# Softmax outputs with features on partitions: values as matmul weights, turned probabilities moving, copied inverses turned to scale them

## The edit

- In the output matmuls of the windowed ("swa") and banded ("ca") prompt units the operands change places: 64 columns of values are the weights, and the turned probabilities move, 384 columns at a time in the windowed units and 128 in the banded ones. The two heads of a pair go to the lower and the upper 64 partitions of the result, which has features on partitions.
- The inverse sums lie along the frames on partitions. VectorE copies each of them 64 times over along the free axis (`inverse_columns`, in the tile SP), TensorE turns this tile with three or two transposes (`repeats`), and ScalarE copies it back from PSUM (`take_repeat`). VectorE scales the result with it elementwise.
- The `mix` jobs keep only the three retention tiles of each block and are placed ahead of the outputs of the last unit. ScalarE and VectorE split the windowed and banded outputs into high and low parts straight from SBUF, in five parts that the first output product waits for at its tiles 3 and 6.
- The output projection takes PSUM banks 4 to 7 in place of 0 to 3, and the job list begins at another bank.

```diff
...
+OUT_BANK = 4
...
             return [({"swa": "swa out", "ca": "ca out", "ca sample": "cas out"}[kind], i)]
+        def repeat_jobs(unit):
+            return [("repeat", *unit)] if unit[0] in ("swa", "ca") else []
         ATT_UNITS = [("ca sample", 0), ("ca", 0), ("ca sample", 1), ("swa", 1), ("ca sample", 2), ("swa", 2), ("ca sample", 3),
...
                     job(k, "act" if u[0] == "swa sample" else "dve")
+            for u in ATT_UNITS[n + 1:n + 2]:
+                for k in repeat_jobs(u):
+                    job(k, "act")
+            if n == len(ATT_UNITS) - 1:
+                for b in range(BLOCKS):
+                    job(("mix", b), "dve")
             for u in ATT_UNITS[max(n, 0):n + 1]:
...
                 job(("cas back",), "dve")
-        MIX_JOBS = [(b, a) for a in range(2) for b in range(BLOCKS if a == 0 else SAMPLE)]
-        for b, a in MIX_JOBS:
-            job(("mix", b, a), "dve")
+        MIXED_PARTS = [("swa", 0), ("swa", 1), ("sample", 0), ("ca", 0), ("ca", 1)]
+        REPEATED = [u for u in ATT_UNITS if repeat_jobs(u)]
         order = {k: n for n, k in enumerate(jobs)}
-        FIRST_BANK = -len(jobs) % 8
+        FIRST_BANK = (OUT_BANK - len(jobs)) % 8
         att_done = signal("att_done", jobs)
...
         out_act = signal("out_act", [k for k in jobs if taker[k] == "act"])
-        mixed_hi = signal("mixed_hi", ["sample"] + MIX_JOBS)
-        mixed_sample_lo = signal("mixed_sample_lo", ["sample"])
+        mixed_hi = signal("mixed_hi", list(range(BLOCKS)) + MIXED_PARTS)
+        mixed_lo = signal("mixed_lo", MIXED_PARTS)
         RET_STEPS = [[("scores", 0)]]
...
             return SM[0:rows, ATT_UNITS.index(u) % 4, ("shift", "sum", "sink", "den", "inv").index(what), 0:n]
+        def repeated(u):
+            return SP[:, REPEATED.index(u) % 3, :, :]
+        def inverse_columns(u, n):
+            return heads(repeated(u)[:, 0:n // 2, :])
+        def mixed_part(x, part):
+            kind, pair = part
+            if kind == "sample":
+                return mixed_cols(x, SAMPLE, 3, 5)
+            first, n = (3, G_SWA) if kind == "swa" else (3 + G_SWA, H_CA // 2)
+            start = block_start(2 * pair)
+            return x[:, first:first + n, start:start + 2 * P].rearrange("p s (b n) -> p s b n", b=2)
+        def mixed_source(part):
+            kind, pair = part
+            if kind == "sample":
+                return MS[:, :, :]
+            first, n = (SWA_OUT, G_SWA) if kind == "swa" else (CA_OUT, H_CA // 2)
+            return T[:, 2 * pair:2 * pair + 2, first:first + n, :].rearrange("p b s n -> p s b n")
         def spread(ap, shape):
...
                     out_act.done(nc.scalar.activation(dst, src, ACT.Copy), k)
+            def take_repeat(l, u):
+                for k in repeat_jobs(u):
+                    n = G_SWA if u[0] == "swa" else H_CA // 2
+                    att_done.wait(act, l, k)
+                    out_act.done(nc.scalar.activation(repeated(u)[:, 0:n, :], bank(k, P * n)
+                                                      .rearrange("p (s n) -> p s n", s=n), ACT.Copy), k)
             act.dma_start(GAIN[:, :, :, :], gains).then_inc(gain_loaded, 16)
...
                         exps(l, ATT_UNITS[n + 2])
+                    take_repeat(l, u)
                     if n == OUT_WEIGHTS:
...
                             hi(l, OUT_UNIT + m)
-                out_dve.wait(act, l, out_jobs(ATT_UNITS[-1])[-1])
-                mixed_hi.done(nc.scalar.activation(mixed_cols(XNH, SAMPLE, 3, 5), MS[:, :, :],
-                                                   ACT.Copy), "sample")
-                for b, a in MIX_JOBS:
-                    att_done.wait(act, l, ("mix", b, a))
-                    n = 4 if b < SAMPLE else 3
-                    src = bank(("mix", b, a), n * P).rearrange("p (t n) -> p t n", t=n)
-                    mixed_hi.done(nc.scalar.activation(mixed_cols(XNH, b, 4 * a, n), src, ACT.Copy),
-                                  (b, a))
+                for b in range(BLOCKS):
+                    att_done.wait(act, l, ("mix", b))
+                    src = bank(("mix", b), 3 * P).rearrange("p (t n) -> p t n", t=3)
+                    mixed_hi.done(nc.scalar.activation(mixed_cols(XNH, b, 0, 3), src, ACT.Copy), b)
+                att_done.wait(act, l, out_jobs(ATT_UNITS[-1])[-1])
+                for part in MIXED_PARTS:
+                    if part[0] != "sample":
+                        out_dve.wait(act, l, out_jobs((part[0], 1 if part[0] == "ca" else 0))[0])
+                    mixed_hi.done(nc.scalar.activation(mixed_part(XNH, part), mixed_source(part), ACT.Copy), part)
                 act.wait_ge(state_stored, 16 * (l + 1))
...
             def finish_probs(l, u):
+                def repeat_inverse(u, n, sums):
+                    inverted.done(nc.vector.reciprocal(small(u, "inv", n), sums), u)
+                    inverted.wait(dve, l, u)
+                    inverse.done(nc.vector.tensor_copy(inverse_columns(u, n), spread(small(u, "inv", n), [P, n, HEAD_DIM])), u)
                 kind, i = u
...
                     exp_done.wait(dve, l, (u, EXPS[kind] - 1))
+                if u in REPEATED[3:]:
+                    out_dve.wait(dve, l, out_jobs(REPEATED[REPEATED.index(u) - 3])[0])
                 if kind == "swa":
...
                     denominator.wait(dve, l, u)
-                    inverse.done(nc.vector.reciprocal(small(u, "inv", 6), small(u, "den", 6)), u)
+                    repeat_inverse(u, 6, small(u, "den", 6))
                 elif kind == "ca":
-                    inverse.done(nc.vector.reciprocal(small(u, "inv", 4), small(u, "sum", 4)), u)
+                    repeat_inverse(u, 4, small(u, "sum", 4))
                 elif kind == "swa sample":
...
                         slot = SWA_OUT if kind == "swa" else CA_OUT
-                        inverse.wait(dve, l, u)
+                        out_act.wait(dve, l, repeat_jobs(u)[0])
                         take(l, k, nc.vector.tensor_tensor(
-                            heads(T[:, i, slot:slot + n // 2, :]), bank(k, n * 64).rearrange("p (h d) -> p h d", h=n),
-                            spread(small(u, "inv", n), [P, n, HEAD_DIM]), ALU.mult))
+                            T[:, i, slot:slot + n // 2, :], bank(k, n * 64).rearrange("p (s n) -> p s n", n=P),
+                            repeated(u)[:, 0:n // 2, :], ALU.mult))
                     elif kind == "swa sample":
...
                             finish_probs(l, v)
+                    if n == len(ATT_UNITS) - 1:
+                        for b in range(BLOCKS):
+                            mixed_hi.wait(dve, l, b)
+                            src = bank(("mix", b), 3 * P).rearrange("p (t n) -> p t n", t=3)
+                            take(l, ("mix", b), nc.vector.tensor_tensor(mixed_cols(XNL, b, 0, 3), src,
+                                                                        mixed_cols(XNH, b, 0, 3).bitcast(F32), ALU.subtract))
                     take_out(l, u)
...
                         take(l, ("cas back",), last)
-                mixed_hi.wait(dve, l, "sample")
-                mixed_sample_lo.done(nc.vector.tensor_tensor(mixed_cols(XNL, SAMPLE, 3, 5), MS[:, :, :],
-                                                             mixed_cols(XNH, SAMPLE, 3, 5).bitcast(F32), ALU.subtract),
-                                     "sample")
-                for b, a in MIX_JOBS:
-                    key, n = ("mix", b, a), 4 if b < SAMPLE else 3
-                    mixed_hi.wait(dve, l, (b, a))
-                    src = bank(key, n * P).rearrange("p (t n) -> p t n", t=n)
-                    take(l, key, nc.vector.tensor_tensor(mixed_cols(XNL, b, 4 * a, n), src,
-                                                         mixed_cols(XNH, b, 4 * a, n).bitcast(F32), ALU.subtract))
+                for part in MIXED_PARTS:
+                    mixed_hi.wait(dve, l, part)
+                    mixed_lo.done(nc.vector.tensor_tensor(mixed_part(XNL, part), mixed_source(part),
+                                                          mixed_part(XNH, part).bitcast(F32), ALU.subtract), part)
                 for m in range(KT):
                     product_wait(dve, l, OUT_UNIT + m)
-                    b = 2 * (m % 2)
+                    b = OUT_BANK + 2 * (m % 2)
                     nc.vector.tensor_tensor(halves(X[:, m, :]), PSUM[:, b:b + 2, 0:HALF], halves(X[:, m, :]), ALU.add)\
...
                     att_done.done(last, key)
+            def repeats(l, u):
+                for key in repeat_jobs(u):
+                    free_bank(l, key)
+                    inverse.wait(pe, l, u)
+                    for s in range(G_SWA if u[0] == "swa" else H_CA // 2):
+                        last = nc.tensor.transpose(bank(key)[:, P * s:P * (s + 1)], repeated(u)[:, s, :], IDENT)
+                    att_done.done(last, key)
             def outs(l, u):
...
                         first = 2 - swa_keys(i)[0]
```

(58 more changed lines are left out.)

## The computation

```python
def sink_attention(q, k, v, valid, sinks):          # 6 heads, 2 key heads, window of 128
    ...
    p = jnp.exp(s - m)
    denom = jnp.sum(p, axis=-1, keepdims=True) + jnp.exp(sk - m)
    return jnp.einsum('bnkgqt,bntkd->bnqkgd', (p / denom).astype(v.dtype), v)

def bias_attention(q, k, v, valid, bias):           # 4 heads, band of 512
    ...
    p = jax.nn.softmax(s, axis=-1)
    return jnp.einsum('bnhqt,bnthd->bnqhd', p.astype(v.dtype), v)

def mixer_prompt(hn, w_in, sinks, rel_table):
    ...
    oa = retention_out(oa, ga).reshape(b, l, H_RET * HEAD_DIM)
    ...
    mixed = jnp.concatenate([oa, ob, oc], axis=-1)  # 6 + 6 + 4 heads of 64

hp = hp + mp @ w_out[l]
```

## Where the time went without the edit

| quantity | value |
|---|---|
| time, median of 3 runs | 1533.93 us (1530.6 to 1535.52) |
| time of the profiled execution | 1531.71 us |
| its span on the core | 1530.1 us |
| TensorE matmul (PE) busy | 1513.9 us, 99% |
| TensorE weight load (PEld) busy | 1438.6 us, 94% |
| VectorE (DVE) busy | 953.1 us, 62% |
| ScalarE (ACT) busy | 603.3 us, 39% |
| GpSimd (POOL) busy | 400.8 us, 26% |
| chain that ended last: PE, DVE, issue, ACT, DMA | 82%, 12%, 3%, 1%, 1% |
| mean granted clock of TensorE | 0.997 of full speed |

### One profiled run, no edit

The page is one execution under the profiler, slowest core; times in us unless marked ns, Lnnn a source line. Parts: engine busy times, 40 slices in busy tenths (PEclk is TensorE's granted clock), DMA queues, the critical chain, the costliest instruction groups (busy, mean ns, idle before and its releaser), DMA issues.

```text
span 1530.1 us, 26593 instructions
## 1 busy us (share of the span) xinstructions
PE 1513.9 (99%) x10426; PEld 1438.6 (94%) x10426; DVE 953.1 (62%) x1638; ACT 603.3 (39%) x1096; POOL 400.8 (26%) x437
## 2 busy tenths in 40 slices
PE   9999999999999999999999999999999999999997
PEld 6899878999999999999988998799999999999997
DVE  3323676579895279973422347757898933899523
ACT  4322167236453135542222412752454521455412
POOL 3280020444222003222305400305342210122223
PEclk9999999999999999999999999999999999999998
DMA  5321254223243224312233212622333332332222
GB/s 208 123 70 56 85 193 173 66 79 141 107 138 110 69 83 138 111 58 83 78 99 128 76 48 94 246 105 74 111 111 131 112 111 74 109 140 83 63 75 88
DMA packets 44456, 162.54 MB, mean 106 GB/s; under 512 B 5792, under 2 KB 8256, under 8 KB 43264
## 3 DMA queue, kind: packets, MB, share of 16 engines
q1 hardware_dynamic: 39680, 129.70, 25.5%
q0 software_dynamic: 2464, 28.26, 4.9%
q10 hardware_dynamic: 2208, 3.15, 0.6%
HBM read 149.08 MB, written 30.88 MB: 118 GB/s over the span
## 4 chain that ended last, share of the span: by engine, by line
PE 82%; DVE 12%; issue 3%; ACT 1%; DMA 1%; POOL 0%; DVEq 0%; POOLq 0%; ACTq 0%; SPq 0%
PE PSUM L1972 30%; PE PSUM L2335 22%; PE PSUM L2022 14%; PE PSUM L2047 8%; PE PSUM L1948 5%; DVE WL L1673 2%; DVE SUM L1666 1%; DVE XN L1678 1%; DVE CT L1725 1%; DVE YL L1735 1%; PE PSUM L2195 1%; DVE EXL L1673 1%; PE PSUM L2200 1%; DVE RS L1262 1%; DVE WL L1257 1%
## 5 line engine op out<-in xcount | busy, mean ns | idle before, releaser
L1257 DVE TENSOR_TENSOR WL<-RAW,WH 128x1024 fp32r<-128x1024 f32 (+2 forms) x140 | 174.7, 1249 | 330.2 <-ACT WH L880 330.1
L880 ACT ACTIVATE WH<-RAW 128x1024 fp32r<-128x1024 f32 (+2 forms) x140 | 129.2, 925 | 476.5 <-PE PSUM L1972 310.1
L2335 PE MATMUL PSUM<-XNH,WH 128*128 128x320 f32 x536 | 166.4, 311 | 0.5 <-DVE WL L1673 0.5
L2335 PE MATMUL PSUM<-XNL,WH 128*128 128x320 f32 x536 | 165.3, 308 | 0.0
L2335 PE MATMUL PSUM<-XNH,WL 128*128 128x320 f32 x536 | 165.1, 308 | 0.0
L1972 PE MATMUL PSUM<-XNH,WH 128*128 128x320 f32 x560 | 128.8, 311 | 1.0 <-DVE XNL L1638 1.0
L831 POOL COPY TAIL<-GP 128x2 f32 x44 | 27.1, 617 | 387.5 <-DVE GP L1772 346.2
L1972 PE MATMUL PSUM<-XNL,WH 128*128 128x320 f32 x560 | 127.2, 308 | 0.0
L1972 PE MATMUL PSUM<-XNH,WL 128*128 128x320 f32 x560 | 127.2, 308 | 0.0
L1972 PE MATMUL PSUM<-YH,WH 128*128 128x320 f32 x544 | 123.7, 308 | 0.5 <-DVE WL L1257 0.5
L1972 PE MATMUL PSUM<-YL,WH 128*128 128x320 f32 x544 | 123.6, 308 | 0.0
(11 more groups left out here) (298 smaller groups left out, 3820.8 us busy)
## 6 DMA issues: line engine op xcount, KB each, us to landing
RAW<-w_gu SPq DMA_DIRECT2D x88, 512.0 KB, 3.9
RAW<-w_in SPq DMA_DIRECT2D x40, 512.0 KB, 3.7
RAW<-w_down SPq DMA_DIRECT2D x32, 384.0 KB, 3.0
RAW<-w_down SPq DMA_DIRECT2D x32, 320.0 KB, 2.9
CAK<-ca_kt SPq DMA_DIRECT2D x16, 512.0 KB, 4.7
CAV<-ca_v SPq DMA_DIRECT2D x16, 512.0 KB, 5.4
RAW<-w_out SPq DMA_DIRECT2D x16, 512.0 KB, 3.7
ca_kt_copy<-ca_kt POOLq DMA_DIRECT2D x16, 512.0 KB, 5.2
```

Source lines behind the costliest of these rows:

```text
L880: nc.scalar.activation(WH[:, s, 0:width], RAW[:, s, 0:width], ACT.Copy).then_inc(hi_ready[s], 1)
L1257: nc.vector.tensor_tensor(WL[:, s, 0:width], RAW[:, s, 0:width], WH[:, s, 0:width].bitcast(F32), ALU.subtract).then_inc(lo_ready[s], 1)
L2335: last = nc.tensor.matmul(out, w[:, P * k:P * (k + 1)], x, start=start and k == 0 and p == 0, stop=stop and k == KT // 2 - 1 and p == 2)
```

## Forecast, written ahead of the run

TensorE was taken as the limit in the attention. Per layer 3.5 us from the output matmuls and 2.5 from the end make 6, in two layers 12 us: 1522 us predicted, between 1513 and 1531.

## Measured

Faster: a run takes 0.5% less time than it did.

| quantity | before | after |
|---|---|---|
| time, median of 5 runs each, same chip | 1532.85 us | 1525.42 us (1523.71 to 1527.51) |
| ratio after to before | | 0.995, 95% interval 0.9939 to 0.9961 |
| profiled execution, its time and span | 1531.71, 1530.1 us | 1527.51, 1525.9 us |

A forecast was written before the change was run, and what follows sets the result against it.

The forecast's parts named there:

- the stated range: Time of the whole kernel after the change: between 1513 and 1531 us, with 1522 us predicted.
- two stand-ins from the trace before: Output matmuls: sized by 128 records of 128 columns (array columns in quarters, 4.3 us) and 8 of 512 (row halves, 2.0).
- the 3.5 us counted: Attention, per layer: 8 us saved in output matmuls, some 6 net of inverse transposes, cut to 3.5 for ScalarE's and VectorE's copies.
- the other term: Output matmuls in the attention: 8 us saved per layer, counted as 3.5 after the added transposes and copies.
- The wait for VectorE's remainders: End of the attention, before the first output product: VectorE's pieces still delay it by 1 to 2 us.

## Afterwards

### Why the forecast held in direction and was too large

The forecast was 12 us, 6 per layer: 3.5 from the output matmuls net of the inverses' turns and copies, and 2.5 from a shorter end of the stage. Measured were 7.4 us (1532.85 to 1525.42, ratio 0.995), inside the stated range.

- **The main cause of the outcome.** The swap halves the output matmuls, and half of that arrives; the rest is hidden, in the later part of the stage behind ScalarE, which before the change was only some 0.4 us ahead of TensorE there. With the output matmuls issued twice, so that they took 19.5 us per layer as before the change (19.7) and not about 10.7, the kernel took 1534.47 us, 9 us more than with the change and 2 more than without it. The end of the stage, from the end of the outputs of the last unit but one to the first product, fell from 7.05 to 3.67 us in each layer, 6.8 us in all. The turned inverses take back much of that: left out, 5 us went. The three don't simply add up (9 and 6.8 less 5 is more than 7.4): with TensorE full again the kernel was 2 us slower than before in spite of the shorter end, so there the inverses, and whatever else the change adds, cost nearer 9.
- **The saving in the matmuls was sized rightly.** By two stand-ins from the trace before, halves of the array were forecast at 0.19 us per record of 384 columns and 0.07 per record of 128. Measured were 0.19 (28 in 5.4 us) and, at full clock, 0.06 (24 in 1.53 us, 32 in 1.97 us). The Trainium skill, on the page "TensorEngine Tiling (Array Packing)" under Performance Considerations, pairs the swap of the two operands with two-fold column tiling where the moving side has 64 columns or fewer, and its Overview gives up to twice the speed; the trace agrees, with 12 matmuls in 1.53 us where 2.89 stood.
- **The step that failed: TensorE was taken for the only limit, and of the extra work of ScalarE and VectorE the forecast said "they will eat part of it, and I count 3.5 us".** It read TensorE, busy 22.00 of 22 us in the middle of the stage, as the limit, and ScalarE, busy 16.00 there, as an engine with room. By the 3.5 us counted, less the 0.9 that the last unit saves behind the mark, the stretch from the stage's first scores to the end of the last unit but one should have become some 2.6 us shorter. It took 57.5 us before, 58.5 in the changed kernel's profile and 56.7 with the clock kept up by idle matmuls: a gain of 0.8 us at most. The room was missing behind the window that was read: from 241 to 251 us of the kernel before, ScalarE was busy 9.59 of 10 us, and it ended the exponentials of the last unit but one at 251.9 us, some 0.4 us before TensorE needed them. A faster TensorE could only wait there, and it did: between 250 and 254 us of the changed kernel ScalarE was busy throughout and TensorE worked 2.4 us. When ScalarE alone rounded two weight tiles one unit earlier, in a place where it had stood idle, 2.0 us per layer moved and none removed, the kernel took 1520.02 us in place of 1525.42, TensorE's six turns ran without a pause, and the stretch took 55.1 us. That is 12.4 us under the kernel before (1532.42 us beside it), the size of the forecast; but the forecast counted on no such move, so it doesn't make its sum right.
- **The first 40 us of the stage gained almost nothing either.** From the first scores to twelve turns at about 240.8 us layer 0 took 40.1 us before, 39.8 with the change, 39.9 with ScalarE's rounding earlier and 39.9 even without the inverses, though the output matmuls of three units lie there. With the output matmuls doubled it took 42.1. Without the inverses TensorE waited there for other things, the longest 1.08 us for a transfer of cached values and 0.61 us for VectorE. What sets the pace in this part wasn't tested.
- **Each engine's place counts by itself.** With ScalarE's and VectorE's halves of the rounding both moved, the changed kernel stayed at 1525.45 us: VectorE's 2.35 us then stood ahead of a copy that TensorE waited 1.30 us for, and in layer 1 the clock fell behind that wait. In the kernel before, the move of both halves gained nothing (1534.25 us against 1532.71). The Trainium skill, on the page "TensorEngine Tiling (Array Packing)" under PSUM Bottleneck, warns that tiling speeds up TensorE but not the emptying of PSUM; the trace agrees only in part: ScalarE's copies of turned probabilities out of PSUM (1.95 us) lie on the chain of waits through the gap, but so do its rounding (1.89) and its exponentials (2.28), which read no PSUM.
- **A cost that was not forecast.** Behind the gap the granted clock stood at 0.50 for about 3.5 us in both layers of the profiled execution, and 32 output records took 3.63 and 3.62 us in place of 1.97. With idle matmuls in the gap the clock stayed at 1.00, and the kernel took 1524.68 us. It doesn't come each time: an execution with the same gap, of the kernel with the retention turns put back, kept 1.00. So it explains some 3.3 us of the profiled execution and part of the spread of the runs (1523.71 to 1527.51 us), not the whole shortfall.
- **The end was sized about right.** 2.5 us per layer were forecast and 3.4 came, but 0.9 of these are the last unit's shorter output matmuls (1.95 to 1.09 us), which the forecast had in the other term. The wait for VectorE's remainders is 0.79 us, where 1 to 2 were expected. The early place of the retention turns gave 1.0 of the 3.4: with them put back behind the last unit the end took 4.65 us (the kernel 1525.21).
- **The inverses' turns were sized low.** 20 turns were forecast at 0.115 us each, 2.3 per layer; in their groups of two and three they took 3.8. ScalarE's copies back took 3.6 where 3.5 were forecast. Without all of it the kernel is 5 us faster (1520.28), 2.6 per layer. In that sum is the start of the stage: VectorE's first copy stands ahead of the last projected features, and TensorE waits 0.86 us for them where it waited 0.50 before the change and 0.49 without the copies.

What stays open: what paces the first 40 us of the stage, and how the 9 us that doubled outputs cost divide between its parts.

### What to carry to other kernels

Where one engine is busy all the time, look at how near the next one is before counting a saving on the first, and look in each part of the stage where the saving is to come: 16.00 of 22 us in the middle looked like room, 9.59 of 10 us behind it was none, and about half of the saving didn't arrive. Work that belongs to a later stage, such as rounding the next weights, is cheap only while it stands in idle time of its engine; once the chain has become shorter, look for it anew, on each engine by itself. When operands change places, count the row scaling that changes its axis: here the inverses' copies and turns cost 5 us of a kernel that gained 7.4.

### What the runs showed of the hardware

With 64 columns of f32 values as weights, on alternating halves of the array's columns, 24 records of 128 moving columns took 1.53 us, 0.064 each. With 128 columns of weights a record of 64 moving columns took 0.12, and the idle matmuls, with 128 moving columns, 0.12 too (18 records in 2.18 us). So two halves cost little more than one record of the whole array; how much of that is overlap and how much the shorter weight load no run tells apart. The granted clock fell to 0.50 behind a stretch in which TensorE had nine transposes and no pause over about 0.6 us, in some executions and not in others; added idle matmuls kept it at 1.00 in both layers of the one that was profiled.
